# Two experts' tokens from one-hot products, and two state copies moved to the start of the expert stream

**Profile.** The page is one execution under the profiler, slowest core; times in us unless marked ns, Lnnn a source line. Parts: engine busy times, 40 slices in busy tenths (PEclk is TensorE's granted clock), DMA queues, the critical chain, the costliest instruction groups (busy, mean ns, idle before and its releaser), DMA issues.

```text
span 1040.2 us, 12928 instructions
## 1 busy us (share of the span) xinstructions
PE 922.5 (89%) x5202; PEld 482.9 (46%) x5202; DVE 391.9 (38%) x617; ACT 180.2 (17%) x443; POOL 81.4 (8%) x83
## 2 busy tenths in 40 slices
PE   7599889898997899998767999999999999999993
PEld 5485667367884444664624333333333333333331
DVE  2038999786333332257442121122111212122115
ACT  2311223232212210011412111011110111111110
POOL 1202222120001223000020000000000000000000
PEclk9799999999998987699578999999999999999997
DMA  9996899787899999999997799999999999999998
GB/s 319 402 360 242 340 402 397 283 334 275 306 297 416 429 428 382 321 367 362 402 339 304 301 425 425 428 426 426 425 428 426 425 425 429 426 427 423 428 414 275
DMA packets 68793, 392.34 MB, mean 377 GB/s; under 512 B 4570, under 2 KB 11278, under 8 KB 47063
## 3 DMA queue, kind: packets, MB, share of 16 engines
q1 hardware_dynamic: 52160, 295.92, 71.8%
q0 software_dynamic: 9200, 81.86, 19.4%
q10 hardware_dynamic: 7392, 13.98, 3.8%
HBM read 386.03 MB, written 49.71 MB: 419 GB/s over the span
## 4 chain that ended last, share of the span: by engine, by line
PE 54%; DMA 30%; DVE 10%; issue 2%; ACT 2%; SPq 1%; POOL 0%; ACTq 0%; POOLq 0%; DVEq 0%
DMA ring<-in_w_exp_up_dram 21%; PE bank L859 14%; PE bank L444 10%; PE bank L877 4%; DVE ring L1393 3%; DMA ring<-in_cache_v_pages_dram,pidx 3%; DVE S L1397 3%; PE bank L741 3%; PE bank L454 3%; PE bank L647 2%; DMA ring<-in_w_in_dram 2%; PE bank L886 2%; PE bank L717 2%; DMA v<-listed_tokens 2%; DMA listed_tokens<-v,didx 1%
## 5 line engine op out<-in xcount | busy, mean ns | idle before, releaser
L859 PE MATMUL bank<-ring,hT 128*64 128x512 f32 x1024 | 228.2, 597 | 12.5 <-DMA ring<-in_w_exp_up_dram 11.5
L859 PEld LDWEIGHTS bank<-ring,hT 128*64 128x64 f32 x1024 | 85.8, 138 | 151.8 <-issue 151.3
L444 PE MATMUL bank<-hT,ring 128*128 128x264 f32 x576 | 139.1, 399 | 5.7 <-DMA ring<-in_w_in_dram 5.7
L877 PE MATMUL bank<-ring,hT 128*64 128x512 f32 x512 | 118.9, 605 | 19.5 <-DVE hT L1796 19.5
L444 PEld LDWEIGHTS bank<-hT,ring 128*128 128x128 f32 x576 | 110.6, 196 | 27.1 <-issue 6.5
L1793 DVE TENSOR_TENSOR hT<-hT,bank 128x256 f32<-128x256 f32 x32 | 19.5, 610 | 217.7 <-ACT hT L1305 203.0
L1393 DVE TENSOR_TENSOR ring<-ring,qbc 128x4096 f32<-128x4096 f32 x16 | 70.7, 4417 | 44.8 <-ACTq L960 42.9
L952 ACT ACTIVATE work<-bank 128x512 f32<-128x512 f32 (+6 forms) x86 | 38.0, 452 | 276.9 <-PE bank L877 184.8
L877 PEld LDWEIGHTS bank<-ring,hT 128*64 128x64 f32 x512 | 40.9, 138 | 77.1 <-issue 77.1
L1397 DVE TENSOR_REDUCE S<-ring 128x64 f32<-128x4096 f32 x16 | 70.6, 4414 | 0.3
L886 PE MATMUL bank<-S,work 64*128 64x512 f32 x256 | 63.6, 615 | 1.5 <-ACT work L952 1.5
(11 more groups left out here) (357 smaller groups left out, 868.8 us busy)
## 6 DMA issues: line engine op xcount, KB each, us to landing
ring<-in_w_exp_up_dram SPq DMA_DIRECT2D x32, 2048.0 KB, 21.5
ring<-in_w_exp_down_dram SPq DMA_DIRECT2D x32, 2048.0 KB, 20.1
ring<-in_w_exp_gate_dram SPq DMA_DIRECT2D x32, 2048.0 KB, 17.1
ring<-in_w_ada_dram SPq DMA_DIRECT2D x12, 2048.0 KB, 13.8
out_dram<-in_state_dil_kv_dram SPq DMA_DIRECT2D x6, 4064.0 KB
ring<-in_w_in_dram SPq DMA_DIRECT2D x11, 2048.0 KB, 21.4
out_dram<-in_state_dil_kv_dram ACTq DMA_DIRECT2D x16, 508.0 KB, 7.9
out_dram<-in_state_dil_kv_dram SPq DMA_DIRECT2D x8, 992.0 KB
```

Of the source, the lines that this page charges most:

```text
L444: i = mm(bk[:, 0:NT], w[:, k, j * P:(j + 1) * P], hT3[:, k, :], start=(k == 0), stop=(k == KC - 1))
L859: i = mm(side(2, half).rearrange("p (m n) -> p m n", m=2), xT[s][:, k, :], w[:, :, k, half * 256:(half + 1) * 256], start=(k == 0), stop=( ...
L877: i = mm(side(4, half), aT[:, a:a + SLOT], w[:, f, half * 512:(half + 1) * 512], start=(f == 0), stop=(f == FC - 1))
```

**Old kernel.**

| what | value |
| --- | --- |
| time of the profiled execution | 1041.99 us |
| its span | 1040.2 us |
| TensorE busy | 922.5 us (89%) |
| VectorE busy | 391.9 us (38%) |
| moved by DMA | 392.34 MB, mean 377 GB/s |
| matmuls of gate and up start, experts 1, 2, 3 | 570.89, 585.00, 598.96 us |
| the same of expert 31 | 1005.52 us |
| last matmul's end, last VectorE step's start | 1023.74, 1035.74 us |

**Task.**

```python
lg = hf @ w_rg + b_rg                      # 4 groups, the best one is taken
le = einsum('nd,gde->nge', hf, w_re) + b_re  # 8 experts a group, the best two
wt = p_grp[:, None] * softmax(v2)
...
order = argsort(flat_e)                    # 528 (token, expert) pairs by expert
...
y = (silu(xblk @ w_eg[e]) * (xblk @ w_eu[e])) @ w_ed[e]   # 1024 -> 512 -> 1024
...
out.at[row_tok].add(y * row_w)
...
dil_sample = concat([buf, new_kv], axis=1)[:, 1:]   # state windows moved by one row: a copy of DRAM to DRAM
```

**Modification.** The one-hot matrix has 128 columns now: 64 for expert 0 and 64 for expert 1 (from the row where expert 1 begins). Its product with the tokens is turned by eight transposes instead of four. So expert 1 takes its tokens from this product too, its gate and up matmuls stand ahead of the turning of the sorted rows, and its down behind it and behind the combining of expert 0. The loads of the sorted rows move from ScalarE's queue to GpSimd's. Two small activations load the tables of Exp and Silu ahead of their use. SyncE's first round of weight loads (experts 2 and 3) stands ahead of the loop, with one 4 MB copy behind each of the two experts; no copy is left behind the loop. (`s < 2` always holds.)

```diff
@@ -169,12 +169,15 @@
         xT = [hT[:, 768 + i * 512:1280 + i * 512].rearrange("p (k s) -> p k s", s=SLOT) for i in range(2)]
         xrow = [v[:, t, 0:DM] for t in range(3)] + [zT[:, 0:DM], zT[0:NA - 4 * P, DM:2 * DM]]
         XT = [(t * P, min(P, NA - t * P)) for t in range(5)]
-        first_pick = [v[:, t, DM:DM + SLOT] for t in range(3)]
+        xT_both = hT[:, 768:1792].rearrange("p (s k c) -> p k s c", s=2, k=KC)
         yrow = [work[:, i * 512:(i + 1) * 512] for i in range(2)]
         pick = [work[:, 1288:1288 + NT], work[:, 1024:1024 + NT]]
         pairs = work[:, 1552:1552 + 2 * NT]
         tokat = qbc[:, 1024:1024 + 2 * NT]
         tokw = work[:, 2080:2080 + 2 * NT]
+        first_pick = [v[:, t, DM:DM + 2 * SLOT] for t in range(3)]
+        first_rows = [tokw[:, 0:512], tokat[:, 0:512]]
+        warm = work[:, 2640:2641]
         grow = [S[:, i * 512:(i + 1) * 512] for i in range(2)]
 
         bank = [ctx.enter_context(nc.psum_tensor(f"bank{i}", [P, 512], F32)) for i in range(8)]
@@ -821,17 +824,17 @@
 
             pe.wait_ge(s_h2, 6)
             pe.wait_ge(s_first, 1)
-            bk = take("first", 4)
-            for t, (t0, tn) in enumerate(TT):
-                for half in range(2):
-                    i = mm(bk[half * SLOT:(half + 1) * SLOT, :], first_pick[t][0:tn, :], h2[0:tn, t, half * 512:(half + 1) * 512],
-                           start=(t == 0), stop=(t == 2))
-            done("first", i)
-            pe.wait_ge(s_firstr, 1)
-            bk = take("firstT", 6)
-            for j in range(4):
-                i = tr(bk[:, j * P:(j + 1) * P], tokw[:, j * P:(j + 1) * P], ident)
-            done("firstT", i)
+            for half in range(2):
+                bk = take(("first", half), (4, 6)[half])
+                for t, (t0, tn) in enumerate(TT):
+                    i = mm(bk[:, :], first_pick[t][0:tn, :], h2[0:tn, t, half * 512:(half + 1) * 512], start=(t == 0), stop=(t == 2))
+                done(("first", half), i)
+            for half in range(2):
+                pe.wait_ge(s_firstr, half + 1)
+                bk = take(("firstT", half), (5, 7)[half])
+                for j in range(4):
+                    i = tr(bk[:, j * P:(j + 1) * P], first_rows[half][:, j * P:(j + 1) * P], ident)
+                done(("firstT", half), i)
 
             def spread_tokens():
 
@@ -848,9 +851,9 @@
             def side(b, half):
                 return bank[b][half * SLOT:(half + 1) * SLOT, :]
 
-            def gate_up(s, nth, load):
-
-                pe.wait_ge(s_xT, nth)
+            def gate_up(s, nth, load, first_two=False):
+
+                pe.wait_ge(s_xT, 2 if first_two else nth)
                 pe.wait_ge(ew_full[3 * s], load)
                 pe.wait_ge(ew_full[3 * s + 1], load)
                 w = ring[:, 3 * s:3 * s + 2, :].rearrange("p m (k n) -> p m k n", k=KC)
@@ -901,10 +904,11 @@
                 turn_acts(n)
                 down(u % 2, n, load)
 
-            gate_up(0, 1, 16)
+            gate_up(0, 1, 16, first_two=True)
             spread_tokens()
             turn_acts(1)
             down(0, 1, 16)
+            gate_up(1, 2, 16, first_two=True)
 
             for t, (r0, rn) in enumerate(XT):
                 pe.wait_ge(s_xrow[(0, 1, 1, 2, 2)[t]], (16, 32, 32, 32, 32)[t])
@@ -928,7 +932,13 @@
                 i = mm(bank[7][32 * g:32 * g + NB, 256:512], alpha_i[0:NB, 0:NB], x[0:NB, 2, g * 256:(g + 1) * 256],
                        start=False, stop=False)
             i.then_inc(s_comb, 1)
-            for u in range(1, UNR):
+            pe.wait_ge(s_yrow, 2)
+            pe.wait_ge(s_grow, 2)
+            pe.wait_ge(s_pick, 2)
+            combine(0)
+            turn_acts(2)
+            down(1, 2, 16)
+            for u in range(2, UNR):
                 expert(u, u + 1, 16 + 16 * (u // 2))
             pe.wait_ge(s_round, 1)
             n_r = pe.value_load(rounds_i[0:1, 0:1], min_val=1, max_val=MAXR)
@@ -1252,6 +1262,7 @@
                 i = copy(g2q[32 * g:32 * g + NB, :], bk[32 * g:32 * g + NB, 0:256])
             freed("g2q", i, s_g2)
             turned_rows(1, 0)
+            A(warm, cst[:, C_COL:C_COL + 1], ACT.Exp)
             for t in (2, 0, 1):
                 turned_back(t)
 
@@ -1259,15 +1270,14 @@
             A(work[:, 400:412], work[:, 400:412], ACT.Exp).then_inc(s_rexp, 1)
             act.wait_ge(s_rlg, 2)
             A(work[:, 420:423], work[:, 420:423], ACT.Exp).then_inc(s_rexp, 1)
-            bk = filled(act, "first")
-            i = copy(tokw[:, 0:512], bk[:, :])
-            freed("first", i, s_firstr)
-            bk = filled(act, "firstT")
-            i = copy(xT[0].rearrange("p (h j) s -> p h j s", h=2), bk[:, :].rearrange("p (j h s) -> p h j s", j=4, h=2))
-            freed("firstT", i, s_xT)
-            act.wait_ge(s_xsd, 6 * 16)
-            for t, (r0, rn) in enumerate(XT):
-                act.dma_start(xrow[t][0:rn, :], xs_d[r0:r0 + rn, :]).then_inc(s_xrow[(0, 1, 1, 2, 2)[t]], 16)
+            for half in range(2):
+                bk = filled(act, ("first", half))
+                freed(("first", half), copy(first_rows[half], bk[:, :]), s_firstr)
+            for half in range(2):
+                bk = filled(act, ("firstT", half))
+                i = copy(xT_both[:, 4 * half:4 * half + 4], bk[:, :].rearrange("p (j s c) -> p j s c", j=4, s=2))
+                freed(("firstT", half), i, s_xT)
+            A(warm, cst[:, C_COL:C_COL + 1], ACT.Silu)
 
             act.sem_inc(s_yrow, 1)
             act.wait_ge(s_gu, 1)
@@ -1279,6 +1289,8 @@
                 freed(("tok", n), i, s_spread)
             act.wait_ge(s_yt, 1)
             copy(yrow[0], bank[4][:, :]).then_inc(s_yrow, 1)
+            act.wait_ge(s_gu, 2)
+            A(sg, bank[2][:, 0:256], ACT.Silu).then_inc(s_sg, 1)
 
             for t, (r0, rn) in enumerate(XT):
                 bk = filled(act, ("xs", t, 0))
...
@@ -1295,9 +1307,11 @@
             act.wait_ge(s_offs, 1)
             act.wait_ge(s_xsA, len(XT))
             act.wait_ge(s_xsV, len(XT))
-            for n in (1, 2):
-                at = act.value_load(offs[0:1, n:n + 1], min_val=0, max_val=NA - SLOT)
-                copy(xT[n % 2], xs3[:, :, bass.ds(at, SLOT)]).then_inc(s_xT, 1)
+            tokens_T(0, 2)
+            tokens_T(1, 3)
+            act.wait_ge(s_yt, 2)
+            act.wait_ge(s_comb, 1)
+            copy(yrow[1], bank[4][:, :]).then_inc(s_yrow, 1)
 
             def expert(u, n):
 
...
@@ -1718,6 +1732,8 @@
             M = work[:, 0:96]
             V.tensor_tensor(M, work[:, 1500:1596], work[:, 1596:1692], ALU.add).then_inc(s_mask, 1)
 
+            cols = work[:, 2080:2080 + 2 * SLOT]
+            link(V.tensor_copy(cols[:, 0:SLOT], cst[:, C_COL:C_COL + SLOT]))
             dve.wait_ge(s_rexp, 2)
             sm4, e2, den = work[:, 430:433], work[:, 420:423], work[:, 436:439]
             link(V.tensor_reduce(sm4, ex, AX.X, ALU.add))
@@ -1743,7 +1759,8 @@
             link(V.tensor_tensor(at_, at_, pos.unsqueeze(1).to_broadcast([P, 2, 96]), ALU.mult))
             link(V.tensor_reduce(dd2, work[:, 1500:1692].rearrange("p (i t e) -> p i t e", i=2, t=3), AX.X, ALU.add))
             V.tensor_copy(didx[:, 0:6].rearrange("p (i t) -> p i t", i=2), dd2).then_inc(s_didx, 1)
-            cols = cst[:, C_COL:C_COL + SLOT]
+            link(V.tensor_scalar(cols[:, SLOT:2 * SLOT], first[:, 1:2].to_broadcast([P, SLOT]), float(NA - SLOT), None, ALU.min))
+            link(V.tensor_tensor(cols[:, SLOT:2 * SLOT], cols[:, SLOT:2 * SLOT], cols[:, 0:SLOT], ALU.add))
             for t, (t0, tn) in enumerate(TT):
                 link(V.tensor_scalar(first_pick[t][0:tn, :], cols[0:tn, :], dd[0][0:tn, t:t + 1], None, ALU.is_equal))
             for t, (t0, tn) in enumerate(TT):
@@ -1787,13 +1804,21 @@
             V.memset(grow[1], 0.0).then_inc(s_grow, 1)
             V.memset(work[:, 512:1024 + NT], 0.0).then_inc(s_pick, 1)
 
-            def activate(n):
+            def multiply(n):
 
                 dve.wait_ge(s_sg, n)
                 V.tensor_tensor(act_g.rearrange("p (j q) -> p q j", j=2), sg.rearrange("p (q j) -> p q j", j=2),
                                 bank[2][:, 256:512].rearrange("p (q j) -> p q j", j=2), ALU.mult).then_inc(s_act, 1)
+
+            def take_turned(n):
+
                 dve.wait_ge(s_aTp, n)
                 V.tensor_copy(aT, bank[3][:, 0:256]).then_inc(s_aT, 1)
+
+            def activate(n):
+
+                multiply(n)
+                take_turned(n)
 
             def choose(u, n):
 
@@ -1808,15 +1833,19 @@
 
             V.tensor_copy(slotid[:, 0:1], rtab[:, 0:1]).then_inc(s_idx, 1)
             activate(1)
+            dve.wait_ge(s_spread, 4)
+            dve.wait_ge(s_g2, 3)
+            choose(0, 1)
+            V.tensor_copy(slotid[:, 1:2], rtab[:, 1:2]).then_inc(s_idx, 1)
+            multiply(2)
             for t, (r0, rn) in enumerate(XT):
                 bk = filled(dve, ("xs", t, 1))
```

(26 more changed lines are left out.)

**Estimate beforehand.** From about 580 us the weight stream at 430 GB/s bounds the kernel. Copies of 24 us less a 14.6 us hole give 9.4 us; small terms zero, a little off for faster copies: 8 us slower, 1051.5 us, range 1046.5 to 1055.

**After the run.** The kernel now needs 1.3% more time.

The changed kernel takes 1056.79 us (median of 4 runs, 1054.25 to 1061.17), the kernel before beside it 1042.97 us; the ratio is 1.0127 with a 95% interval of 1.0096 to 1.0157. The time lies above the range that was given (1046.5 to 1055 us).

A forecast was written before the change was run, and what follows sets the result against it.

The forecast's parts named there:

- The copies were free before: At the kernel's end, the two copies run beneath 34.8 us of TensorE and VectorE work and cost nothing.
- the 21.69 us at the last up weight: At expert 31, the prediction said it waits 21.69 us for its up weight, until 1005.4 us.
- What they cost in the stream: In the weight stream, two copies of 4.16 MB, 8.32 MB at 327 GB/s, add some 24 us.
- the whole hole of 14.6 us: Before expert 1 frees its slots, DMA engines idle 14.6 us between 540 and 580 us; the change closes all of it.
- its sum of 9.4: At the last up weight, 24 us of copies less 14.6 us of idle time: 9.4 us later, 4.8 at the least.
- Small terms ahead of expert 0: Before expert 0, 1.28 us of Exp table load leaves the chain; twice the products, turns and evictions add about as much: zero.

**Why the prediction was right in kind and wrong in size.**

**The main cause.** The changed kernel is slower because two 4 MB copies were moved from behind the last weight, where they were free, into a weight stream that sets the end. With both copies put back behind all weights the kernel took 1039.0 us (ratio 0.9961); with both in the stream 1056.8 us (1.0127). The kernel before with the copies moved alone took 1060.8 us (1.0152). Moving them costs 16 to 17 us, and the rest of the change gains about 4 (with the copies put back, 0.9961 of the time before).

**The copies were free before: right.** The prediction said that the tail of 34.8 us behind the last up weight waited for no copy. With the two copies left out of the kernel before, the ratio was 1.0013 (0.9982 to 1.0045), and the tail again 34.8 us. One reading beside it was wrong: the 21.69 us at the last up weight are the time from its issue to its landing, and TensorE stood still for only 0.58 us of it; the landing at 1005.4 us, on which the sum rests, is right.

**What they cost in the stream: right in size.** The prediction took 8.32 MB at 327 GB/s and called it some 24 us; that division gives 25.4. In the changed kernel the engines are full and move 347 GB/s while the first copy runs and 348 to 359 while the second does, against 427 GB/s for weights; at 355 GB/s the two copies are 23.4 us, at 347 they are 24.0. So the 24 came out, by a slip that went the right way.

**How much of it the idle time pays back: this step failed.** The prediction held that the whole hole of 14.6 us closes, which left 9.4 us, and took a little off, to 8. In the changed kernel 6.0 us of idle DMA time are left between 540 and 600 us (15.1 before, all six windows of 10 us counted), so 9.1 us were paid back and not 14.6: 23.4 - 9.1 = 14.3 us, and 13.8 us were measured. Of the idle time that is left 5.8 us stand at 540 to 560 us, most of it ahead of the first load of expert 2's weights, and the first copy is queued behind those. It can't reach it. That hole had been 1.8 us in the window 540 to 550 and grew to 4.7 there. The 1.4 us that the prediction took off its sum of 9.4 were not seen either.

**Small terms ahead of expert 0, counted as zero: wrong too.** The prediction let the shorter chain (a table load of 1.28 us less) stand against the larger products. But expert 0's gate and up, which free the slots for expert 2's first weights, ended 10.5 us later, at 553.2 instead of 542.7 us. Of these, 3.3 us had come up ahead of the change (the square root that ends the chain of the second normalization stands at 500.40 instead of 497.12 us), and 6.8 us are the product of the one-hot matrix with the tokens: 11.5 us of TensorE time instead of 4.7. By line, matmuls of the product, kernel before:

```profile
L827 PE MATMUL bank<-v 128*64 128x512 f32 (+1 forms) x12 | 4.7, 916 | 4.7 <-issue 4.7
```

and the changed kernel:

```profile
L830 PE MATMUL bank<-v 128*128 128x512 f32 (+1 forms) x12 | 11.5, 1111 | 4.3 <-issue 4.3
```

and the kernel with both copies at the end:

```profile
L830 PE MATMUL bank<-v 128*128 128x512 f32 (+1 forms) x12 | 7.8, 784 | 4.3 <-issue 4.3
```

Before and in the changed kernel the median of the twelve matmuls is 1.06 us, as long as one takes at the low clock (0.50, which is 1.2 GHz). With 64 columns each, the two halves went to two halves of a bank and ran side by side; with 128 columns they run one behind the other. The Trainium skill, in "TensorE: Matmul & The Clock Gate", section "Why this matters for your kernels", says that matmuls with few output partitions run concurrently when each lands in a column group of its own; the trace of before agrees (12 matmuls of 0.59 to 1.12 us in 4.7 us of busy time), and the change gave that up. The rest is the clock: in the kernel with both copies at the end the same wide product took 7.8 us; the granted clock is 0.84 there between 530 and 540 us, 0.50 in the changed kernel. By these two, about 3.1 of the 6.8 us are width and 3.7 the clock of that execution, an estimate, as the narrow product had the low clock for most of its time too.

That the wide product made the hole at 540 to 560 us grow is not shown. With the product at 7.8 us the hole was still 4.2 us. With the copies moved alone and the old narrow product (4.9 us) it was 3.8 us, when the square root came 5.6 us late; with the two copies left out and the root 7.3 us late it was 1.9 us, as before (1.8 + 0.1). What sets its size stays open.

**The rest of the change gains, and uses up the hole.** Computing expert 1's gate and up early frees its slots sooner (expert 3's gate weight is issued at 568.56 instead of 578.10 us). Everything but the copies, this order with it, is worth 4 us. It also takes away part of the idle time that the copies were meant to fill: with both copies at the end only 11.0 us of idle time are left, 6.8 us of them behind 550 us, where a copy can reach. With one copy moved the kernel took 1043.2 us (0.9994), 3.4 us more than with none; the second copy then found no hole and cost 13.9 us. That second copy is the size of the whole loss.

**What stays open.** The sum of copy time less filled idle time meets the ratios of the changed kernel and of the five others measured to within about 3 us. Against the spans of the very executions from which the idle times were read it misses by up to 7.3 us: with the two copies left out the idle time was 14.0 us, 1.1 less than before, and the span 6.2 us longer. That execution ran 7.3 us late already at the square root of the second normalization, ahead of everything that was changed; with that difference taken off for each kernel, and 23.4 us for two copies, the sum meets all six spans to within 2.5 us. Why that part differs from execution to execution isn't known. Whether moving the row loads to GpSimd's queue or the early table loads had a share in the 4 us wasn't tried. How much of the 6.8 us would come back with the product in two halves again wasn't tried.

**What to carry to other kernels.**

A transfer behind the last load that the compute needs cost nothing here, as the compute tail was longer than it; the same transfer ahead of that load, in a stream that sets the end, cost about its whole DMA time less the idle time that it really filled. Count that idle time in the schedule after the change, only behind the place in the queue where the transfer stands, and put in no more bytes than it holds. And idle time in which a small transfer runs that others wait for (here a gather) isn't free: its last piece took 6.7 us ahead of the weight stream, 18.3 beside weights and 23.7 behind an early copy and beside weights.

**What the runs showed of the hardware.**

- Copies from DRAM to DRAM fill the DMA engines (share 1.02 to 1.07) at 347 to 359 GB/s, where weights reach 427 GB/s at a share of 1.00 to 1.02.
- A small load is slowed by bulk traffic on another queue: the last 64 KB of the gather took 6.7 us from issue to landing ahead of the weight stream, 18.3 us beside weights, and 23.73 us where a 4 MB copy was still running at its issue and weights followed. The Trainium skill, in "DMA: Bandwidth & Descriptors", section "Queues, rings and completion order", says that each engine takes turns between the queues that have work, packet by packet. The trace agrees in kind: with the first copy issued early, at 529.24 us on SyncE's queue, the last scatter of GpSimd's queue was issued at 534.90 and landed at 547.8 us, while the copy ran on until about 556 (283 to 332 GB/s from 546 to 556); the scatter was not held until the copy's end.
- The issue of a load behind a copy can itself take long: 3.93 us for expert 4's gate in the changed kernel and 5.44 us for expert 3's with one copy moved, where 0.33 us is usual. The DMA engines were full meanwhile (share 0.99 to 1.02), so no idle time came of it.
- The product's twelve matmuls took 11.5 us where the granted clock stayed at 0.50 (1.2 GHz) until 548 us, and 7.8 us in the kernel with both copies at the end, where the clock rose on the way (0.90 in the mean of 532 to 536 us). The same code, 3.7 us apart.
- The part ahead of the change isn't as steady as the totals: the square root named above stands between 497.1 and 504.5 us in the seven profiles. A term of a few us is read better from a mark just ahead of the change than from the span.
